# The sample group's attention, moved to other places of the order written out by hand

## The chip, the cores and the metric

The kernel runs on one core of one Trainium2 chip. The metric is the time on the device in microseconds; the median of three runs of the kernel before is compared with that of the changed kernel.

## The reference, cut to what matters

Two groups of tokens go through the same two layers: a prompt of 512 tokens and 8 samples of one token each, which attend to cached keys and values. All is float32. The second layer's mixer is the attention that the change touches:

```python
def dilated_branch(q, span_k, span_v, idx, valid, bias):
    kg, vg = take(span_k, idx), take(span_v, idx)
    logits = einsum('bqhd,bqkhd->bqhk', q, kg) * SCALE + bias
    logits = where(valid, logits, NEG)
    m = max(logits); e = exp(logits - m); s = sum(e)
    return einsum('bqhk,bqkhd->bqhd', e / s, vg), m + log(s)

# 3 groups (window, dilation): (128, 1), (512, 4), (2048, 16); 8 heads of 64
q, k, v = rmsnorm(h @ w_qkv ...)          # per group
out = merge_groups(outs, lses)            # softmax over the groups' lse
x = x + out @ attn_w_out
new_cache = [stack([k, v]) per group]     # for the prompt, and for the samples
```

Merging by the lse is the same as one softmax over the keys of all three groups, and so the kernel computes it.

## The kernel before, in words

**Stages.** In order: short convolution, gated feed-forward (FFN) of layer 0, then QKV projection with the attention (`S_QKV`, some 600 to 915 us in the trace), the output projection with the rest of the attention (`S_WO`, "the tail" here, to 969 us), and the FFN of layer 1. Every product is done as three products of float32r parts (`hh`, `hl` by `wh`, `wl`), a chunk of 128 output columns at a time, in `products` (L1528): for each of 8 values of `k` it issues six matmuls of 260 columns. Each weight chunk is loaded by SP into one of four slots `wraw`, its high part is taken by ACT (`split_hi`, L715) and its low part by DVE (`split_lo`, L1030).

**The engines' orders are written out by hand.** Every engine has its own list, and semaphores tie them. The projection has 36 chunks: 9 (`c` = 0 to 8) for each of 4 pairs of heads (`p`). From pair 1 on, a pair's chunks carry the attention of the pair before, `p - 1`. The prompt's work there is split in units `n` of one class of positions (4 a pair): `unit_logits` (into bank `M`, L1701, and into `B0`, `B1`, L1711), `unit_max` on DVE (L1252, L1256), exp on ACT (L880), `unit_transpose` on PE, three copies on ACT (`pt_copies`, L891 to L894; each increments `pt_kept`), `unit_values` on PE (L1738, L1743). From pair 1 on `products` has one accumulator, so a chunk waits (`free_acc`) until DVE has read the chunk before (`tile_out`, or `part_residual` in the tail).

**The samples' attention** of a pair runs beside it. SP writes the new query rows to DRAM (L523) and reads them back broadcast (`query_rows`, L501) beside the cached keys (`cache_rows`, L493). DVE multiplies and sums them in three groups (`key_products` L1350, `key_sums` L1356); PE turns the sums into logits (`sample_logits`, L1787, L1793); DVE takes the maximum (`sample_max`, L1361, L1362); ACT exponentiates (`sample_exp`); DVE scales (`sample_norm`); PE transposes (`sample_probs`); DVE copies (`sample_pts`, L1374, L1375); PE multiplies by the cached values (`sample_values`, L1815: six instructions for each of the 8 samples, with 2 columns each); ACT and DVE take the result (`sample_y`, L943, L1382). `samp_v` is incremented after the last sample; SP waits for it before it overwrites the values with the next pair's keys, as `skv` is shared. In pairs 0 to 2 all of `sample_values` stands inside chunk 8, one sample ahead of each `k`.

**SP's list.** In chunk `cc` it runs `sample_loads(p - 1, c)`, at `c == 8` the table of biases, and then `weights(cc + 6)`, which waits until the slot's last chunk is split. `pair_rows_out` writes the prompt's new keys and values of a pair in nine DMAs (L512, L516).

**The tail.** Four units of the last pair run around eight chunks of the output projection, `part_products(0)` to `(7)`; for `j` = 0 to 3 PE has: `unit_transpose`, the next `unit_logits`, `part_products(2j + 2)`, `unit_values`, `part_products(2j + 3)`. Then come the last `sample_probs`, `sample_values` and the last quarter of the projection (L1907).

Functions that the diff touches, and what calls them:

Of the kernel before, what the change touches and what calls it, by code (L numbers as in the profile page):

```python
# [26 lines left out]
DK = D // P  # L27
# [116 lines left out]
def build(nc, x_prompt, x_sample, state_sc, cache1, cache4, cache16, state_ffn, norm_mix, norm_ffn, sc_w_in,  # L144
# [10 lines left out]
    with ExitStack() as ctx:  # L155
# [248 lines left out]
        def _(sp):  # L404
# [124 lines left out]
            def sample_loads(ps, c):  # L529

                if c == 0:
# [6 lines left out]
                    query_rows(ps, 0, skv[:, 1], skv_in[1])  # L538
                elif c == 2:
# [18 lines left out]
                elif c == 6:  # L558
                    pair_rows_out(ps)
# [141 lines left out]
        def _(act):  # L701
# [279 lines left out]
            sample_y(p - 1, B0)  # L981
            pair_y(p - 1)
            keep_kv(p, 2)
            for j in range(NCLS):
                exp_unit(n0 + j, 0)
# [3 lines left out]
                if j == 3:  # L989
                    sample_exp(p)  # L990
# [31 lines left out]
        def _(dve):  # L1022
# [372 lines left out]
            for cc in range(9 * NP_):  # L1395
# [4 lines left out]
                if p and c == 8:  # L1400
                    sample_pts(p - 1, B0)
# [28 lines left out]
                if p and c == 7:  # L1430
                    sample_norm(p - 1)
                if p >= 2 and c == 0:
                    sample_y(p - 2, B0)
# [15 lines left out]
            for j in range(NCLS):  # L1449
# [3 lines left out]
                if j == 0:  # L1453
                    keep_rows(p)
                part_residual(2 * j)
                unit_scale(n)
                unit_inv(n)
                if j == 3:
                    sample_max(p, M[:, 0])
# [3 lines left out]
                if j:  # L1463
                    unit_o(n - 1, N[:, 1])
                splits(S_WO, 0, 2 * j)
                if j == 3:
                    sample_norm(p)
                part_residual(2 * j + 1)
                if j == 3:
                    sample_pts(p, M[:, 0])  # L1470
                splits(S_WO, 0, 2 * j + 1)
                if j < 3:
                    key_products(p, j)
                    key_sums(p, j)
            unit_o(n0 + 3, N[:, 1])
# [36 lines left out]
        def _(pe):  # L1512
# [179 lines left out]
            def unit_logits(n, between=None):  # L1692
# [4 lines left out]
                last = n > (NP_ - 1) * NCLS  # L1697
                if n and not last:
                    pe.wait_ge(pt_kept, 3 * n)
# [7 lines left out]
                if last:  # L1707
                    pe.wait_ge(pt_kept, 3 * n - 1)
# [111 lines left out]
            for cc in range(9 * NP_):  # L1820
# [17 lines left out]
                if p and c == 8:  # L1838
                    sample_probs(p - 1, B0)
# [9 lines left out]
                if p and c == 6:  # L1849
                    pe.wait_ge(row_kept, p)  # L1850
                    sample_logits(p - 1, B0)

# [3 lines left out]
                elif p and c == 8:  # L1856
                    inserts = {k: (lambda b=k, ps=p - 1: sample_values(ps, B0, b, b + 1)) for k in range(DK)}
# [12 lines left out]
            query_row_transpose(p)  # L1870
            n_read(NP_, 1)
# [9 lines left out]
            for j in range(NCLS):  # L1881
                unit_transpose(n0 + j, N)
                if j < 3:
                    unit_logits(n0 + j + 1)
                    part_products(2 * j + 2)
                    if j == 2:
# [86 lines left out]
```

## Time and profile before

| | us |
|---|---|
| median of 3 runs | 1373.34 |
| the three runs | 1370.7, 1373.34, 1373.74 |
| the profiled execution | 1373.74 |
| its span | 1372.2 |
| TensorE matmul busy (PE) | 1344.0, 98% |
| weight load busy (PEld) | 1307.5, 95% |
| VectorE busy (DVE) | 726.6, 53% |
| ScalarE busy (ACT) | 528.1, 38% |
| mean granted TensorE clock | 0.994 |

The span is what the profile covers, 1.54 us less than the execution's time. Busy shares are averages over all stages. Times in rows are in us from the span's start. PE, DVE and ACT are TensorE, VectorE and ScalarE; SPq is the queue of SyncE, whose rows are DMAs issued. A row of the timeline gives start, length, engine, line, operation, output<-input, count, and in square brackets the idle time ahead of it with what ended it.

### The profile page before, as it was taken

What the parts mean: (1) busy time and instruction counts of PE and PEld (TensorE: products, weight loads), DVE (VectorE), ACT (ScalarE), POOL (GpSimd) and SP (SyncE); (2) the same over time, 40 slices, a digit from 0 to 9 for tenths busy, and PEclk for the clock granted to TensorE, in tenths of its full rate; (3) what the DMA queues carried; (4) which work ended last, traced back from release to release, by engine and by line L of the source; (5) the groups of instructions that cost most, each with busy time, mean ns of one, the idle gap of its engine ahead of it and who ended that gap; (6) DMA issues with size and microseconds to landing.
All of it is one profiled execution on the core that took longest, in us unless ns stands there. A gap on an engine that the chain in (4) does not pass through costs nothing.

```text
span 1372.2 us, 27663 instructions
## 1 busy us (share of the span) xinstructions
PE 1344.0 (98%) x11153; PEld 1307.5 (95%) x11153; DVE 726.6 (53%) x1170; ACT 528.1 (38%) x839; POOL 21.1 (2%) x50
## 2 busy tenths in 40 slices
PE   6999999999999999999999999999999999999998
PEld 5999999999999999999989998888899999999998
DVE  4655566555555533344555645648665555553222
ACT  4322234333333322333454544546443333332121
POOL 0000000000000000000000000000000000000000
PEclk9999999999999999999999999999899999999999
DMA  6345534664445445533665445439235443444331
GB/s 176 93 134 170 158 96 155 205 178 122 132 132 178 113 134 167 160 108 120 195 184 162 149 135 158 144 122 268 55 108 167 138 153 107 158 142 152 107 91 63
DMA packets 256585, 195.16 MB, mean 142 GB/s; under 512 B 6581, under 2 KB 250789, under 8 KB 255362
## 3 DMA queue, kind: packets, MB, share of 16 engines
q1 hardware_dynamic: 253528, 139.17, 35.9%
q0 software_dynamic: 1792, 54.43, 11.0%
q8 instruction: 53, 0.87, 0.3%
q10 hardware_dynamic: 1194, 0.54, 0.1%
q14 instruction: 18, 0.15, 0.0%
HBM read 186.60 MB, written 65.21 MB: 184 GB/s over the span
## 4 chain that ended last, share of the span: by engine, by line
PE 88%; DVE 4%; DMA 3%; issue 2%; SPq 1%; ACT 1%; DVEq 0%
PE acc L1528 78%; PE acc L1556 2%; DMA skv<-new_rows 2%; PE N L1751 1%; PE acc L1815 1%; PE M L1517 1%; DVE wl L1030 1%; PE N L1517 1%; DMA new_rows<-row_q 1%; PE M L1701 1%; DMA wraw<-in_sc_w_in_dram 1%; PE M L1815 1%; PE acc L1517 1%; DVE big L1252 0%; PE M L1556 0%
## 5 line engine op out<-in xcount | busy, mean ns | idle before, releaser
L1528 PE MATMUL acc<-hh,wh 128*128 128x260 f32 x2288 | 467.4, 285 | 2.5 <-DVEq L1304 1.3
L1528 PE MATMUL acc<-hh,wl 128*128 128x260 f32 x2288 | 461.8, 283 | 0.0
L1528 PE MATMUL acc<-hl,wh 128*128 128x260 f32 x2288 | 460.6, 283 | 0.0
L715 ACT ACTIVATE wh<-wraw 128x1024 fp32r<-128x1024 f32 (+1 forms) x212 | 220.5, 1040 | 600.1 <-PE acc L1528 580.7
L1528 PEld LDWEIGHTS acc<-hh,wh 128*128 128x128 f32 x2288 | 353.4, 189 | 6.0 <-DVEq L1304 2.1
L1528 PEld LDWEIGHTS acc<-hh,wl 128*128 128x128 f32 x2288 | 352.9, 189 | 0.0
L1528 PEld LDWEIGHTS acc<-hl,wh 128*128 128x128 f32 x2288 | 352.0, 188 | 0.0
L1030 DVE TENSOR_TENSOR wl<-wraw,wh 128x1024 fp32r<-128x1024 f32 (+1 forms) x212 | 254.2, 1199 | 172.3 <-ACT wh L715 168.8
L1528 PE MATMUL acc<-yh,wh 128*128 128x260 f32 x848 | 172.8, 285 | 1.5 <-DVE x L1440 1.5
L1528 PE MATMUL acc<-yl,wh 128*128 128x260 f32 x848 | 170.9, 283 | 0.0
L1528 PE MATMUL acc<-yh,wl 128*128 128x260 f32 x848 | 170.8, 283 | 0.0
L1528 PEld LDWEIGHTS acc<-yh,wh 128*128 128x128 f32 x848 | 130.9, 189 | 2.9 <-DVE x L1440 1.9
L1528 PEld LDWEIGHTS acc<-yl,wh 128*128 128x128 f32 x848 | 131.3, 189 | 0.0
L1528 PEld LDWEIGHTS acc<-yh,wl 128*128 128x128 f32 x848 | 130.9, 189 | 0.0
L1194 DVE TENSOR_TENSOR u<-acc,r 128x512 f32<-128x512 f32 x44 | 30.4, 692 | 120.4 <-PE acc L1528 119.2
L814 ACT ACTIVATE sv<-cv 128x536 f32<-128x536 f32 x44 | 28.7, 652 | 73.6 <-DVE cv L1073 73.6
L1064 DVE TENSOR_TENSOR x<-acc,x 128x520 f32<-128x520 f32 (+1 forms) x24 | 16.8, 699 | 63.0 <-PE acc L1528 60.3
L1202 DVE TENSOR_TENSOR t<-sv,r 128x512 f32<-128x512 f32 x44 | 30.5, 693 | 31.6 <-ACT sv L814 31.6
L1071 DVE SCALAR_TENSOR_TENSOR cv<-u,params,cv 128x536 f32<-128x536 f32 x52 | 40.4, 777 | 10.1 <-ACT cv L754 7.5
L880 ACT ACTIVATE big<-big,small 128x768 f32<-128x768 f32 x32 | 30.0, 938 | 36.9 <-DVE small L1256 35.6
L1073 DVE SCALAR_TENSOR_TENSOR cv<-u,params,cv 128x536 f32<-128x536 f32 x52 | 40.4, 776 | 6.5 <-DVE cv L1071 0.3
L1283 DVE TENSOR_TENSOR big<-acc,r 128x512 f32<-128x512 f32 x24 | 16.6, 690 | 47.8 <-PE acc L1528 47.8
(218 smaller groups left out, 1109.1 us busy)
## 6 DMA issues: line engine op xcount, KB each, us to landing
out_dram<-in_cache_kv_d_dram POOLq DMA_DIRECT2D x24, 1364.0 KB, 6.2
wraw<-in_ffn_w_gate_dram SPq DMA_DIRECT2D x44, 512.0 KB, 3.9
wraw<-in_ffn_w_up_dram SPq DMA_DIRECT2D x44, 512.0 KB, 3.9
wraw<-in_attn_w_qkv_dram SPq DMA_DIRECT2D x36, 512.0 KB, 3.9
out_dram<-in_cache_kv_d_dram POOLq DMA_DIRECT2D x8, 2044.0 KB, 8.4
wraw<-in_ffn_w_down_dram SPq DMA_DIRECT2D x32, 448.0 KB, 3.8
wraw<-in_sc_w_in_dram SPq DMA_DIRECT2D x24, 512.0 KB, 3.8
wraw<-in_ffn_w_down_dram SPq DMA_DIRECT2D x16, 512.0 KB, 4.0
```

What stands on the lines that cost most here:

```text
L715: nc.scalar.activation(wh[c % 2][:, 0:k], wraw[:, c % 4, 0:k], ACT.Copy).then_inc(hi_done, 1)
L814: nc.scalar.activation(sv[:], cv[:], ACT.Silu).then_inc(silu_ready, 1)
L880: nc.scalar.activation(lg[h2], lg[h2], ACT.Exp, bias=small[:, 8 * h2 + 1:8 * h2 + 2], scale=-1.0, accum_out=small[:, 8 * h2 + 2:8 * h2 + 3 ...
L1030: V.tensor_tensor(wl[c % 2][:, 0:k], wraw[:, c % 4, 0:k], wh[c % 2][:, 0:k].bitcast(F32), ALU.subtract).then_inc(split_done, 1)
L1071: ch.after(V.scalar_tensor_tensor(out=cv[:], in0=u[:, 1:1 + CO], scalar=params[:, bass.ds(f + w1, 1)], in1=cv[:], op0=ALU.mult, op1=ALU.add))
L1073: V.scalar_tensor_tensor(out=cv[:], in0=u[:, 2:2 + CO], scalar=params[:, bass.ds(f + w2, 1)], in1=cv[:], op0=ALU.mult, op1=ALU.add).then_i ...
L1194: V.tensor_tensor(u_prompt, acc[:, 0, :, 0:HP], prompt(r), ALU.mult)
L1202: V.tensor_tensor(prompt(t1), conv_prompt(sv), prompt(r), ALU.mult)
L1517: return T.transpose(out, in_, ident[0:k, 0:k])
L1528: ins = T.matmul(acc[:, par, h2, 0:HALF], w[c % 2][:, k, :], a[:, k0 + k, h2, :], start=(first and k == 0 and n == 0), stop=(last and k == ...
L1556: ins = T.matmul(dst[:, h2, 0:HALF], w[c % 2][:, k, :], a[:, k, h2, :], start=(first and n == 0), stop=(last and n == 2))
L1815: ins = T.matmul(bank[:, OUT][:, 2 * b:2 * b + 2], sval(ps, g)[0:n, b, :], pts[0:n, g, 2 * b:2 * b + 2], start=(g == 0), stop=(g == NG - 1))
```

## The change

It changes only the order of things on each engine; no instruction is added or removed, except that the waits move.

```diff
# SP, sample_loads
+                elif c == 1:
+                    pair_rows_out(ps)
                 elif c == 2:
...
-                elif c == 6:
-                    pair_rows_out(ps)
# ACT, tail
             keep_queries(p, M[:, 0])
-            sample_y(p - 1, B0)
             pair_y(p - 1)
             keep_kv(p, 2)
+            sample_y(p - 1, B0)
             for j in range(NCLS):
+                if j == 3:
+                    sample_exp(p)
                 exp_unit(n0 + j, 0)
                 step(S_WO, 0, 2 * j)
                 exp_unit(n0 + j, 1)
                 scale_unit(n0 + j)
-                if j == 3:
-                    sample_exp(p)
# DVE, chunks
                 if cc:
                     tile_out(cc - 1)
-                if p and c == 8:
-                    sample_pts(p - 1, B0)
...
                 if c in SUMS and p >= SUMS[c][0]:
                     normalise(p - SUMS[c][0], SUMS[c][1])
...
                     sample_norm(p - 1)
+                if p and c == 8:
+                    sample_pts(p - 1, B0)
# DVE, tail
+                if j == 3:
+                    sample_norm(p)
                 part_residual(2 * j)
                 unit_scale(n)
                 unit_inv(n)
+                splits(S_WO, 0, 2 * j)
+                if j:
+                    unit_o(n - 1, N[:, 1])
                 if j == 3:
-                    sample_max(p, M[:, 0])
                     dve.wait_ge(wo3_hi, 1)
                     dve.wait_ge(kv_out, 16 * 9 * p)
                     V.tensor_tensor(wo_l, wo_raw, wo_h.bitcast(F32), ALU.subtract).then_inc(wo3_lo, 1)
-                if j:
-                    unit_o(n - 1, N[:, 1])
-                splits(S_WO, 0, 2 * j)
-                if j == 3:
-                    sample_norm(p)
                 part_residual(2 * j + 1)
-                if j == 3:
-                    sample_pts(p, M[:, 0])
                 splits(S_WO, 0, 2 * j + 1)
                 if j < 3:
                     key_products(p, j)
                     key_sums(p, j)
+                if j == 2:
+                    sample_max(p, N[:, 0])
+                if j == 3:
+                    sample_pts(p, M[:, 0])
# PE, unit_logits
-                last = n > (NP_ - 1) * NCLS
-                if n and not last:
+                if n:
                     pe.wait_ge(pt_kept, 3 * n)
...
                 if between:
                     between()
-                if last:
-                    pe.wait_ge(pt_kept, 3 * n - 1)
# PE, chunks
-                if p and c == 8:
-                    sample_probs(p - 1, B0)
                 if p and c and c % 2 == 0:
                     unit_transpose(n, M)
...
                     sample_logits(p - 1, B0)
+                if p and c == 8:
+                    sample_probs(p - 1, B0)
...
                 elif p and c == 8:
-                    inserts = {k: (lambda b=k, ps=p - 1: sample_values(ps, B0, b, b + 1)) for k in range(DK)}
+                    inserts = {k: (lambda b=k - 4, ps=p - 1: sample_values(ps, B0, b, b + 1)) for k in range(4, 8)}
+                elif p >= 2 and c == 0:
+                    inserts = {k: (lambda b=k + 4, ps=p - 2: sample_values(ps, B0, b, b + 1)) for k in range(4)}
# PE, tail
             query_row_transpose(p)
+            sample_values(p - 1, B0, 4, NS)
             n_read(NP_, 1)
             kv_transpose(p, 2)
...
             for j in range(NCLS):
+                if j == 3:
+                    pe.wait_ge(samp_m, NP_)
                 unit_transpose(n0 + j, N)
                 if j < 3:
                     unit_logits(n0 + j + 1)
                     part_products(2 * j + 2)
+                    unit_values(n0 + j, N[:, 1])
                     if j == 2:
-                        pe.wait_ge(neg_ready, 8 * NP_)
-                        sample_logits(p, M[:, 0])
-                    unit_values(n0 + j, N[:, 1])
+                        sample_logits(p, N[:, 0])
                     part_products(2 * j + 3)
```

## Rows read from the trace of the kernel before

**Rows 1.** The page: each engine's busy time, share of the span, instructions.
```profile
PE 1344.0 (98%) x11153; PEld 1307.5 (95%) x11153; DVE 726.6 (53%) x1170; ACT 528.1 (38%) x839; POOL 21.1 (2%) x50
```

**Rows 2.** Timeline of PE, chunk 8 of pair 1: samples 0 and 1.
```profile
728.75 0.73 PE L1815 MATMUL acc<-cv,skv 128*128 128x2 f32 x6
...
730.14 0.72 PE L1815 MATMUL acc<-cv,skv 128*128 128x2 f32 x6
```

**Rows 3.** Chain that ended last, chunk 0 of pair 2: its 48 products.
```profile
742.22 5.77 PE acc L1528 x48
```

**Rows 4.** Timeline of SP's queue, pairs 1 to 3.
```profile
667.73 5.95 SPq L409 DMA_DIRECT2D wraw<-in_attn_w_qkv_dram  x2
...
674.34 0.42 SPq L501 DMA_DIRECT2D skv<-new_rows  x1
...
710.17 0.63 SPq L512 DMA_DIRECT2D out_dram<-big  x1
710.84 5.29 SPq L516 DMA_DIRECT2D out_dram<-big  x8
...
742.56 0.37 SPq L409 DMA_DIRECT2D wraw<-in_attn_w_qkv_dram  x1
...
834.63 0.34 SPq L501 DMA_DIRECT2D skv<-new_rows  x1
...
884.74 3.24 SPq L512 DMA_DIRECT2D out_dram<-big  x1
```

**Rows 5.** Timeline of DVE: key products of pairs 1 and 3, normalise of chunk 8.
```profile
679.59 1.23 DVE L1350 TENSOR_TENSOR skv<-skv 128x1024 f32<-128x1024 f32 x1 [2.86 <-DMA skv<-new_rows]
...
731.42 0.21 DVE L1322 SCALAR_TENSOR_TENSOR samp<-big,gq 128x8 f32<-128x8 f32 x1
...
843.31 1.23 DVE L1350 TENSOR_TENSOR skv<-skv 128x1024 f32<-128x1024 f32 x1 [2.85 <-DMA skv<-new_rows]
```

**Rows 6.** Waits of PE, 600 to 1000 us: total, times, longest.
```profile
PE N L1517 <- ACT big L902: 1.5, 3, 0.9
```

**Rows 7.** Timeline of PE, first logits of the tail.
```profile
918.97 1.13 PE L1701 MATMUL M<-big 64*128 64x512 f32 x4 [0.20 <-DVE yl L1382]
```

**Rows 8.** Timeline of ACT in the tail.
```profile
914.62 0.52 ACT L715 ACTIVATE wh<-wraw 128x384 fp32r<-128x384 f32 x1 [9.12 <-PE acc L1528]
...
918.81 1.02 ACT L915 ACTIVATE big<-N 128x1024 f32<-128x1024 f32 x1 [0.90 <-PE N L1517]
...
928.42 0.59 ACT L894 ACTIVATE big<-N 128x512 f32<-128x512 f32 x1
```

**Rows 9.** Timeline of PE, first unit of the tail's loop.
```profile
927.82 1.13 PE L1701 MATMUL M<-big 64*128 64x512 f32 x4
...
932.17 0.61 PE L1743 MATMUL N<-big 128*64 128x64 f32 x16
```

**Rows 10.** Timeline of DVE, the tail's loop.
```profile
932.36 0.70 DVE L1440 TENSOR_TENSOR x<-acc,x 128x520 f32<-128x520 f32 x1
...
948.01 0.68 DVE L1252 CUSTOM_DVE_ANT_0 big<-M,big 128x512 f32<-128x512 f32 x1
...
953.98 0.46 DVE L1361 TENSOR_SCALAR u<-M 16x323 f32<-16x323 f32 x1
...
956.23 1.21 DVE L1030 TENSOR_TENSOR wl<-wraw,wh 128x1024 fp32r<-128x1024 f32 x1
```

**Rows 11.** Timeline of PE, last unit: samples' logits, part_products(7), samples' values.
```profile
950.42 0.39 PE L1787 MATMUL M<-y,newh 32*16 32x128 f32 x2 [0.73 <-DVE small L1256]
...
953.77 0.81 PE L1528 MATMUL acc<-yh,wh 128*128 128x260 f32 x2
...
959.14 2.84 PE L1815 MATMUL M<-cv,held 128*128 128x2 f32 x24 [0.36 <-DVE cv L1375]
...
962.99 5.28 PE L1815 MATMUL M<-cv,held 128*128 128x2 f32 x24
```

**Rows 12.** Stretches: busy times of PE, PEld, DVE, ACT, POOL, then granted clock, DMA.
```profile
964.00:966.00 2.00, 2.00 (x11) 2.00 (x11) 0.69 (x1) 0.15 (x1) 0.00 (x0) 0.50 0.61 147
```

## The prediction

> **What bounds the kernel now.** The head of the page comes first: TensorE is busy in 1344.0 of 1372.2 us, 98%, DVE in 53% and ACT in 38% [rows 1]. The change adds and removes no instruction, so all it can do is to open or close gaps on TensorE, or to alter its clock. Then the waits of TensorE between 600 and 1000 us: they are short, and the largest, 1.5 us in three places, are for the root mean square that follows DVE's work in chunk 3 of each pair [rows 6]. So there is little to win, and much to lose wherever TensorE is made to wait for DVE, ACT or a load. Then the timelines of SP and DVE, to find what is already late [rows 4, 5], and those of all engines in the tail, where a unit follows another with next to no slack [rows 8 to 11].
>
> **The chunks.** Six instructions of `sample_values` and one `k` of products repeat every 1.39 us [rows 2]; 48 products alone take 5.77, 0.72 for a `k` [rows 3]; so one sample costs 0.67. Moving four samples from chunk 8 to the next pair's chunk 0 shortens the one by 2.7 us and lengthens the other by as much: nothing for TensorE.
>
> *`sample_pts` later.* DVE now does it behind `normalise`, which in pair 1 ends at 731.63 [rows 5]; two copies of 0.2 follow: 731.9. The four products ahead of the first sample start at 728.75, the place of sample 0 before [rows 2], and take 2.9: 731.6. TensorE waits 0.25 in each of three pairs: **+0.75**. If ACT's work moves forward with the earlier transposes it is 0.
>
> *`samp_v` later.* In pairs 2 and 3 SP reached this wait at 742.93, behind a weight load [rows 4], when the samples had been done for 3 us. Now chunk 0 starts at 742.22 - 2.67 = 739.55, and sample 7 is done behind three periods of 1.39 and one sample: 744.4. The key and query loads start 1.5 us later.
>
> *`pair_rows_out` in chunk 1.* SP takes 0.63 + 5.29, to 716.13, for the nine DMAs [rows 4]. Before, SP was waiting there: its two weight loads span 667.73 to 673.68 and the query rows of group 1 are issued at 674.34 [rows 4]. Now the nine stand between the two loads: 667.73 + 0.4 + 5.96 + 0.4 = 674.5 instead of 673.68, 0.8 late, and the bytes of the nine are ahead in the same queue; I take 1.0. That these rows decide is seen in DVE: `key_products` starts at 679.59 after 2.86 us of waiting for them, behind it in DVE's list are `tile_out` (which frees the accumulator), `unit_max`, the split and `normalise`, and TensorE waits at the end of that chain [rows 5, 6]. So each us that they land later is a us of TensorE.
>
> Pair 1 has only this: +1.0. In pair 3 the first query rows are issued at 834.63 and awaited by DVE until 843.31 [rows 4, 5]; they come 1.5 later, which covers the 1.0 of the second rows: +1.5. Pair 2 has slack for the first rows, but its load now starts behind GpSimd's cache copy as in pair 3: I take +1.5 too. Together **+4.0**. Bounds: 0 if the loads' slack swallows all; upwards, a DMA of the nine took 3.24 instead of 0.63 beside a cache copy [rows 4], 2.6 more in each pair, so +10.
>
> By the Trainium skill ("DMA: Bandwidth & Descriptors", section "Queues, rings and completion order") each DMA engine takes the descriptors of one issuing engine's queue in ring order. That speaks against the new place of the nine, and is the mechanism of rival 2.
>
> **Into the tail.** TensorE now does four samples ahead of `kv_transpose`: 24 instructions in 2.84 us [rows 11], against 2.67 saved in chunk 8. Before, some 2.7 us of gaps lay between the last chunk and the first logits at 918.97 [rows 7], which this fills. But ACT's `sample_y` is now behind `keep_kv`, 1.02 long [rows 8], which waits for `kv_transpose`, and the logits wait for `sample_y` of both engines. From the end of chunk 8, 914.6 (ACT's next instruction starts at 914.62 [rows 8]) - 2.67 = 911.9: 2.15 of sums, values and the query transpose, 2.84 of samples, 0.95 of transposes: 917.85; then 1.02 and some 0.35 on ACT, 0.35 on DVE, and the semaphores: 919.6 instead of 918.97 [rows 7, 8]: **+0.6**.
>
> **Units 0 and 1 of the tail.** The logits into `M` now wait for all three copies of `pt_copies`. The third ends at 929.01 [rows 8]; the logits started at 927.82 [rows 9]: 1.25 us later, with the rest of the logits right behind. Of this 0.35 was a wait anyway, since TensorE had finished the values at 932.78 and the residual on DVE, 932.36 + 0.70, freed the accumulator at 933.06 [rows 9, 10]. 0.9 for each of two units: **+1.8**. Bounds: 0 if DVE, not TensorE, is last; 2.5 if nothing was spare.
>
> **Unit 2, and what is queued behind `sample_max`.** This is the largest term. The logits of the samples no longer wait for `neg_ready` (0.73 [rows 11]), and this wins back the 1.25 of the unit: after them TensorE stands where `part_products(7)` started before, at 953.8 in the old times [rows 11]. But `part_products(7)` needs `part_residual(6)`, and in DVE's list `sample_max` now stands ahead of `unit_max` of unit 3, and that ahead of the residual. Before, DVE ran `unit_max` at 948.01 [rows 10], under `part_products(6)`. Now, behind the logits: maximum 0.95 (0.46 and as much again), `unit_max` of two heads 2.3 (0.68, 0.48 and two reads, twice; 948.01 to 950.28), `sample_norm` 0.5, residual 0.7 [rows 10], with semaphores 4.6 us in which TensorE has nothing: `part_products(7)` starts at 958.4.
>
> Behind that residual DVE still has, ahead of `sample_pts`: scale and reciprocals 0.9, split 1.21, `unit_o` 0.37, `wo_l` 1.2, residual 0.7, split 1.21, and the copies 0.35 (split and residual as in [rows 10]): 964.3. The products and transposes of TensorE (2.4 + 1.7) lie under it. The first value matmuls start at 964.3 instead of 959.14 [rows 11]: **+5.2** at full clock. Bounds: from below 0, if the wait is somehow covered; nothing else can cover it, as all of TensorE's list behind it needs the accumulator.
>
> **The clock.** 24 sample matmuls took 2.84 us at 959.14 and 5.28 at 962.99 [rows 11], and in that stretch the granted clock was 0.50, 1.2 GHz, behind a stretch of two-column matmuls [rows 12]. The new 4.6 us gap and the wait for `sample_pts` make it likely that the first 24 run at 1.2 GHz as well (+2.4), and the transposes and values ahead of and between them (+0.9). I take somewhat over half: **+1.9**, between 0 and +3.3; a fall at the new samples ahead of the tail would add 1.5.
>
> The Trainium skill ("TensorE: Matmul & The Clock Gate", Part 1) puts it so: "the default state is throttled, and activity releases the throttle." By that rule the long gap costs its full clock price; it is rival 1.
>
> **Sum.** 0.75 + 4.0 + 0.6 + 1.8 + 5.2 + 1.9 = 14.25. The profiled execution took 1373.74: 1388.0; the median of the runs is 0.4 lower: **1387.5 us**.
>
> **Rivals.**
> 1. The clock stays at 1.2 GHz from the gap to the end of the samples, and falls once more at the new samples ahead of the tail: 1.4 + 1.5 above the forecast, 1390.5. For it the 0.50 [rows 12], against it the dense products in the gap's wake. 0.15.
> 2. The nine output DMAs hold the query rows up by their whole transfer, some 3.3 us a pair instead of 1.0: +7 over the forecast's term, 1394.5. For it that DVE waits for exactly these rows [rows 5]; against it that nine issues of 0.65 us spread the bytes. 0.12.
> 3. The loads are hidden: DVE's list has room in chunks 1 and 2, and the term of 4.0 is 0. 1383.5. Against it the wait of 2.86 [rows 5]. 0.15.
> 4. Faster: the clock. If the activity around the samples' logits, which no longer have a gap ahead, keeps 2.4 GHz to the end, the second 24 matmuls give 2.4 back, the output projection behind them about 1.6, the stretch around the logits 1.6 and the lost gap 0.7: 6.3 less. It decides only where the other terms come to less than 6, so `part_residual(6)` must not be late: 1371. 0.04. With the chain of DVE half hidden beside it the two cancel, 1373: 0.03.
> 5. The forecast: 0.51.
>
> **Range and chances.** 1380 to 1394 takes in the forecast, rivals 1 and 3 and part of 2, and the bounds of the clock. A measurement tells 0.2%, 2.7 us, from no change. Faster 0.04, within 0.03, slower 0.93.
>
> **What would show it.** In the profile after: a wait of TensorE of about 4.5 us on DVE's residual (L1440's line) ahead of the last but one products; one of 1.5 to 2 us on the copies of `sample_pts`; logits of units 1 to 3 that start behind the third copy, and a period of the tail's units of 9.85 us instead of 8.95; `key_products` in chunk 2 starting about 1 us later against TensorE's chunks; a granted clock of 0.5 around and behind the long wait. A gap of under 2 us at `part_residual(6)` would show the main step wrong; query rows that land as before, the load term; and a full clock through the samples, the last.

## The result: 1.6% slower, and the profile after

The changed kernel takes 1395.05 us (median of four runs, 1393.7 to 1395.93), the kernel before 1373.05 in the same comparison (four runs): 1.0163 times as long, with an interval of 1.0145 to 1.018. The forecast was 1387.5, within 1380 to 1394: the sign is right, and the time is 1 us above the range.

The profiled execution took 1394.49 us, 20.75 more than before's 1373.74. The head of the page after gives its span, and the busy time, share and count of matmuls and of weight loads:

```profile
span 1392.9 us, 27664 instructions
...
PE 1348.9 (97%) x11153; PEld 1312.0 (94%) x11153; DVE 727.9 (52%) x1170; ACT 528.3 (38%) x839; POOL 21.2 (2%) x50
```

The page counts 4.9 us more of busy TensorE than [rows 1] with the same work; the other 15.8 of the span's 20.7 are gaps. Products are one line further down in the changed file (L1529 for L1528). The waits of TensorE from 600 to 1000 us name them. The columns are the total us, how often, and the longest:

```profile
PE acc L1529 <- DVEq L1304: 10.3, 4, 5.4
PE acc L1529 <- DVE x L1440: 5.2, 2, 4.4
PE M L1701 <- ACT big L894: 3.5, 3, 1.2
PE M L1701 <- DVE yl L1382: 1.7, 1, 1.7
...
PE M L1813 <- DVE cv L1375: 1.0, 1, 1.0
```

Before, no group of waits here came to more than 1.5 us in all [rows 6], and the longest single wait was 1.0; now two groups on DVE hold single waits of 5.4 and 4.4 us. To place all 20.7 us, I follow one landmark through both traces, ACT's first copy of a pair's queries (`row_q<-M`), which stands in chunk 0 of each pair and ahead of the tail:

| stretch | before | after | more | forecast |
|---|---|---|---|---|
| up to pair 1 | 655.54 | 655.21 | -0.3 | 0 |
| pair 1 | 86.72 | 86.38 | 2.3 | 1.25 |
| pair 2 | 85.75 | 93.21 | 7.5 | 1.75 |
| pair 3 | 88.76 | 89.85 | 1.1 | 1.75 |
| tail: to the first key product | 10.92 | 16.18 | 2.6 | 0.6 |
| to the third (units 0 and 1) | 17.94 | 19.62 | 1.7 | 1.8 |
| to the first value matmul (unit 2) | 13.51 | 18.89 | 5.4 | 5.2 |
| from there to the end | 413.06 | 413.56 | 0.5 | 1.9 |
| sum | | | 20.7 | 14.25 |

In the changed kernel the chunk 8 ahead of the landmark holds four samples fewer, 2.67 us [rows 2, 3], which now come behind it. In pairs 2 and 3 this cancels, as it moves both ends. Pair 1's interval has only its late end moved, so 2.67 is added to its difference, and taken off that of the tail's first line, where the last four samples now lie.

**Pair 2** is the largest line. The timeline of GpSimd shows a cache copy:

```profile
750.69 0.49 POOL L651 DMA_DIRECT2D out_dram<-in_cache_kv_d_dram  x1 [50.36 <-PE acc L1529]
```

and that of SP what it issued next:

```profile
755.92 0.37 SPq L409 DMA_DIRECT2D wraw<-in_attn_w_qkv_dram  x1
756.34 4.42 SPq L512 DMA_DIRECT2D out_dram<-big  x1
760.79 5.65 SPq L516 DMA_DIRECT2D out_dram<-big  x8
766.49 0.49 SPq L409 DMA_DIRECT2D wraw<-in_attn_w_qkv_dram  x1
767.02 0.67 SPq L527 DMA_DIRECT2D new_rows<-row_kv  x1
767.73 0.42 SPq L501 DMA_DIRECT2D skv<-new_rows  x1
```

L512 and L516 are the nine DMAs of `pair_rows_out`. Their issue, 0.63 + 5.29 us in pair 1 before [rows 4], takes 4.42 + 5.65 here, and the query rows of group 1 (L501) go out at 767.73. What waits for them is DVE, and TensorE behind DVE:

```profile
773.88 1.23 DVE L1350 TENSOR_TENSOR skv<-skv 128x1024 f32<-128x1024 f32 x1 [8.96 <-DMA skv<-new_rows]
775.02 0.68 DVE L1295 TENSOR_TENSOR big<-acc,r 128x512 f32<-128x512 f32 x1
```

The timeline of TensorE over the same stretch:

```profile
775.89 0.80 PE L1529 MATMUL acc<-hh,wh 128*128 128x260 f32 x2 [5.41 <-DVEq L1304]
...
779.96 0.64 PE L1529 MATMUL acc<-hh,wh 128*128 128x260 f32 x2
780.39 0.64 PE L1529 MATMUL acc<-hl,wh 128*128 128x260 f32 x2
...
783.73 0.40 PE L1529 MATMUL acc<-hl,wh 128*128 128x260 f32 x2
783.97 0.40 PE L1529 MATMUL acc<-hh,wl 128*128 128x260 f32 x2
```

DVE has been idle for 8.96 us when the rows land; behind `key_products` (L1350) in its list stand the residual reads (L1295, L1302, L1304) that free the accumulator. TensorE gets it at 775.89, 5.41 us late. A row here is two matmuls, and the rows then follow each other every 0.43 us (779.96, 780.39), later every 0.24 (783.73, 783.97). The windows show why: behind the length stand the busy us (and instructions) of PE, PEld, DVE, ACT and POOL, then the granted clock, the DMA share and GB/s:

```profile
772.00:774.00 2.00, 0.00 (x0) 0.00 (x0) 0.12 (x1) 0.00 (x0) 0.00 (x0) 1.00 0.40 101
774.00:776.00 2.00, 0.11 (x1) 0.11 (x1) 1.81 (x4) 0.00 (x0) 0.00 (x0) 0.64 0.01 3
776.00:778.00 2.00, 2.00 (x9) 2.00 (x10) 1.93 (x7) 0.78 (x1) 0.00 (x0) 0.50 0.00 0
778.00:780.00 2.00, 2.00 (x11) 2.00 (x11) 1.94 (x6) 1.28 (x4) 0.00 (x0) 0.50 0.03 8
780.00:782.00 2.00, 2.00 (x13) 2.00 (x13) 0.52 (x2) 1.45 (x2) 0.00 (x0) 0.65 0.60 179
```

From 776 to 780 the clock is 0.50, that is 1.2 GHz. The chain of waits gives the price:

```profile
775.89 8.48 PE acc L1529 x48
```

48 products took 5.77 us in [rows 3], 8.48 here: 2.7 us for the clock on top of the 5.41 of the wait. Pair 3 has a wait of 3.00 at the same place, but the kernel before had waits in this pair too, 0.62, 1.02 and 0.85, so it loses only 1.1.

How late these rows came is seen where DVE starts on them. DVE in pairs 2 and 3 before:

```profile
765.35 1.23 DVE L1350 TENSOR_TENSOR skv<-skv 128x1024 f32<-128x1024 f32 x1 [2.41 <-DMA skv<-new_rows]
...
854.17 1.23 DVE L1350 TENSOR_TENSOR skv<-skv 128x1024 f32<-128x1024 f32 x1 [5.26 <-DMA skv<-new_rows]
```

and in pairs 1 and 3 after:

```profile
681.55 1.23 DVE L1350 TENSOR_TENSOR skv<-skv 128x1024 f32<-128x1024 f32 x1 [5.15 <-DMA skv<-new_rows]
...
864.68 1.23 DVE L1350 TENSOR_TENSOR skv<-skv 128x1024 f32<-128x1024 f32 x1 [6.55 <-DMA skv<-new_rows]
```

Counted from each pair's landmark, with the 2.67 us of the moved samples taken off in pairs 2 and 3:

| | issued later | from issue to landing, before and after | landed later | the pair lost |
|---|---|---|---|---|
| pair 1 | 0.95 | 5.23, 6.57 | 2.3 | 2.3 |
| pair 2 | 4.8 | 4.37, 6.12 | 6.5 | 7.5 |
| pair 3 | 0.8 | 6.06, 6.31 | 1.05 | 1.1 |

So the rows are late twice: they are issued later, and with the nine DMAs ahead of them in the queue they also take longer to land, 1.3 and 1.75 us in pairs 1 and 2.

**The tail.** The changed order shows in five groups of TensorE (their counterparts are [rows 7], [rows 9] and [rows 11]):

```profile
929.82 2.08 PE L1701 MATMUL M<-big 64*128 64x512 f32 x4 [1.73 <-DVE yl L1382]
...
942.20 1.13 PE L1701 MATMUL M<-big 64*128 64x512 f32 x4 [1.17 <-ACT big L894]
...
973.00 0.80 PE L1529 MATMUL acc<-yh,wh 128*128 128x260 f32 x2 [4.44 <-DVE x L1440]
...
979.34 2.84 PE L1813 MATMUL M<-cv,held 128*128 128x2 f32 x24 [0.99 <-DVE cv L1375]
...
983.38 5.28 PE L1813 MATMUL M<-cv,held 128*128 128x2 f32 x24
```

The first logits of the tail (929.82) waited 1.73 us for DVE's `sample_y`; the logits of unit 1 (942.20) 1.17 for ACT's third copy (L894), as those of units 2 and 3 do; `part_products(7)` (973.00) 4.44 for `part_residual(6)`; the values (979.34) 0.99 for `sample_pts`. The first 24 value matmuls take 2.84 us as before. DVE's rows say what the 4.44 is made of:

```profile
968.60 0.48 DVE L1361 TENSOR_SCALAR u<-N 16x323 f32<-16x323 f32 x1 [5.68 <-PE N L1791]
969.12 0.48 DVE L1362 TENSOR_REDUCE small<-u 16x1 f32<-16x323 f32 x1
969.53 0.67 DVE L1252 CUSTOM_DVE_ANT_0 big<-M,big 128x512 f32<-128x512 f32 x1
...
971.38 0.48 DVE L1256 CUSTOM_DVE_ANT_0 big<-acc,big,small 128x256 f32<-128x256 f32 x1
...
971.97 0.38 DVE L1368 TENSOR_SCALAR cv<-cv,small 16x323 f32<-16x323 f32 x1
972.27 0.68 DVE L1440 TENSOR_TENSOR x<-acc,x 128x520 f32<-128x520 f32 x1
...
979.02 0.18 DVE L1374 COPY cv<-M 128x32 f32<-128x32 f32 x1
```

### The profile page after: what moved, and what is told of

It reads as the page before. It is cut to its first block, busy times and chain, and to the rows that moved or that the text cites. A ratio compares the mean times of both kernels' runs of the same rounds, so it can differ in the third digit from the quotient of the medians.

```text
span 1392.9 us, 27664 instructions
## 1 busy us (share of the span) xinstructions
PE 1348.9 (97%) x11153; PEld 1312.0 (94%) x11153; DVE 727.9 (52%) x1170; ACT 528.3 (38%) x839; POOL 21.2 (2%) x50
## 4 chain that ended last, share of the span: by engine, by line
PE 91%; DVE 2%; SPq 2%; DMA 2%; issue 1%; ACT 1%; DVEq 0%
PE acc L1529 79%; PE acc L1557 2%; DMA skv<-new_rows 1%; PE N L1518 1%; PE N L1749 1%; SPq L516 1%; PE M L1701 1%; PE acc L1813 1%; PE M L1518 1%; PE acc L1518 1%; PE acc L1709 1%; DMA wraw<-in_sc_w_in_dram 1%; PE M L1813 1%; DVE wl L1030 1%; SPq L512 0%
## 5 line engine op out<-in xcount | busy, mean ns | idle before, releaser
L1529 PE MATMUL acc<-hh,wh 128*128 128x260 f32 x2288 | 468.6, 286 | 10.8 <-DVEq L1304 10.3
L1529 PE MATMUL acc<-hh,wl 128*128 128x260 f32 x2288 | 462.7, 284 | 0.0
L1529 PE MATMUL acc<-hl,wh 128*128 128x260 f32 x2288 | 461.8, 283 | 0.0
L1529 PEld LDWEIGHTS acc<-hh,wh 128*128 128x128 f32 x2288 | 355.0, 189 | 14.5 <-DVEq L1304 11.9
L1529 PEld LDWEIGHTS acc<-hh,wl 128*128 128x128 f32 x2288 | 354.2, 189 | 0.0
L1529 PEld LDWEIGHTS acc<-hl,wh 128*128 128x128 f32 x2288 | 353.6, 189 | 0.0
L1529 PE MATMUL acc<-yh,wh 128*128 128x260 f32 x848 | 173.1, 285 | 5.2 <-DVE x L1440 5.2
L1529 PE MATMUL acc<-yh,wl 128*128 128x260 f32 x848 | 171.2, 283 | 0.0
L1529 PE MATMUL acc<-yl,wh 128*128 128x260 f32 x848 | 171.0, 283 | 0.0
L1529 PEld LDWEIGHTS acc<-yh,wh 128*128 128x128 f32 x848 | 131.4, 190 | 6.7 <-DVE x L1440 5.6
L1529 PEld LDWEIGHTS acc<-yl,wh 128*128 128x128 f32 x848 | 131.5, 189 | 0.0
L1529 PEld LDWEIGHTS acc<-yh,wl 128*128 128x128 f32 x848 | 131.3, 189 | 0.0
L1071 DVE SCALAR_TENSOR_TENSOR cv<-u,params,cv 128x536 f32<-128x536 f32 x52 | 40.4, 777 | 10.1 <-ACT cv L754 7.5
```

The lines of the kernel that those rows point to most:

```text
L1071: ch.after(V.scalar_tensor_tensor(out=cv[:], in0=u[:, 1:1 + CO], scalar=params[:, bass.ds(f + w1, 1)], in1=cv[:], op0=ALU.mult, op1=ALU.add))
L1529: ins = T.matmul(acc[:, par, h2, 0:HALF], w[c % 2][:, k, :], a[:, k0 + k, h2, :], start=(first and k == 0 and n == 0), stop=(last and k == ...
```

## The experiments

Fifteen kernels ran. Each median is compared with runs of the kernel before taken beside it on the same chip; those medians lay between 1374.1 and 1375.4. The kernel before scatters there from 1370 to 1379, with 8 of its 111 runs between 1382 and 1388, so a single profile can be off by several us, and the ratios with their intervals carry the verdicts. The ratios are not quotients of the medians; the two differ by up to 0.12%.

**The three parts alone.** The first is only this, in `sample_loads`:

```diff
+                elif c == 1:
+                    pair_rows_out(ps)
...
-                elif c == 6:
-                    pair_rows_out(ps)
```

> The kernel before with one part of the change: the nine output DMAs of pair_rows_out in chunk 1 instead of chunk 6. Theory (the nine delay the query rows of group 1, and a cache copy of GpSimd beside them makes their issue long): TensorE waits in chunk 3 of pairs 1 to 3 for tile_out, some 2 us in pair 1, 4 to 7 in pair 2 with the clock's fall behind the wait, 1 to 2 in pair 3; together +8 to +11 us. Rival (pair 2's long wait comes from samp_v being later, so that the loads meet the cache copy): the first part alone costs under +3 us.

Measured: 1385.84 us against 1374.53, ratio 1.0087 [1.0054, 1.012], **+11.3**. The pairs took 89.48, 93.15 and 88.90 in its profile, against 86.72, 85.75 and 88.76. Pair 2 repeats the changed kernel: an issue of 4.31 us for L512 and a wait of TensorE of 5.21. The forecast was +8 to +11. The move of nine output DMAs is about half of the loss.

The second is the split of the samples: the chunk and `sample_y` edits of the diff, with four samples in chunk 0 and ahead of the tail. Its core:

```diff
-                    inserts = {k: (lambda b=k, ps=p - 1: sample_values(ps, B0, b, b + 1)) for k in range(DK)}
+                    inserts = {k: (lambda b=k - 4, ps=p - 1: sample_values(ps, B0, b, b + 1)) for k in range(4, 8)}
+                elif p >= 2 and c == 0:
+                    inserts = {k: (lambda b=k + 4, ps=p - 2: sample_values(ps, B0, b, b + 1)) for k in range(4)}
```

> The kernel before with another part alone: half of sample_values in the next chunk 0 and in the tail, sample_probs and sample_pts later, sample_y behind keep_kv in the tail. Theory: nothing in the pairs, +0.4 us at the first logits of the tail and about +2 from the clock that falls to 1.2 GHz there: +2 to +3 us. Rival (samp_v later is what delays pair 2): +5 us or more, with a wait in chunk 3 of pair 2.

Measured: 1374.67 against 1374.53, 1.0005 [0.9989, 1.0021]. The tail's entry is as in the changed kernel (10.44 us from `row_q` to `row_kv`, a wait of 1.73, clock 0.50 behind it), a local price of 2.7 us up to the first key product; the total shows none of it, though its interval reaches to +2.9. In this profile pair 3's first key product starts at 840.75, and TensorE's three waits of before's pair 3, 2.5 us together, are missing. The same holds of the later kernel with the split and the old `sample_y`; but the tail alone, which has no split, lacks them too, while three other kernels without it have 2.4 to 3.7 us there. So the split may give this back by its shorter chunk 8, or it is scatter. For scatter speaks that in the two last kernels below, where pair 3 has no such waits, the pairs take 256.14 us with the split (the four samples counted) and 256.05 without. Both forecasts of this kernel, +2 to +3 and +5 or more, missed.

The third is the rest of the tail of the diff, with `unit_logits`; `sample_y` and the samples keep their old places.

> The kernel before with the tail's part alone: logits behind all three copies, the samples' logits in N, sample_max ahead of unit 3's unit_max. Theory: +0.9 for each of units 0 and 1, +4.5 at part_products(7), +1 behind it at sample_pts: +7 us, between +6 and +9. Rival (the chain behind the samples' logits was hidden and the lost time of the changed kernel in the tail is only the clock's): under +4 us.

Measured: 1381.37, 1.0056 [1.0039, 1.0073], **+6.8**. The waits are there: 4.44 at `part_products(7)`, 0.99 at the values, 1.18 at each of three logits. From `row_q` to the first value matmul 49.6 instead of 42.37 us, +7.2, against 1.8 + 5.2 forecast. The three parts sum to 11.3 + 0.1 + 6.8 = 18.2 of the whole's 22.0.

**The nine undone in the changed kernel**, all else as changed:

```diff
-                elif c == 1:
-                    pair_rows_out(ps)
...
+                elif c == 6:
+                    pair_rows_out(ps)
```

> The changed kernel with pair_rows_out back in chunk 6. Theory: 9 to 11 us less than the changed kernel, 1384 to 1386. If the three parts simply add, it is the kernel before plus what the samples' part and the tail's part cost alone. Rival (the parts hide each other): less than 6 us are won.

Measured: 1382.46, 1.0062 [1.0041, 1.0083], +7.9 on the kernel before and so about 14 less than the whole's 22.0, where 9 to 11 were forecast. With the 11.3 of the move alone this brackets its share. In pair 2 of its profile (1388.64 us, 6 above the median) TensorE still waits 2.02 us, now for the first query rows. They were issued at the same place as in the changed kernel, 1.3 us later than before since their loads wait for `samp_v`, but DVE could start on them only 10.7 us after their issue; in the changed kernel and with the split alone it starts 6.4 and 6.3 us after it, without a wait.

**Order or traffic?** The same nine DMAs in chunk 2, behind the chunk's query and key loads:

```diff
                     fresh_rows(ps, 0, skv[:, 0], skv_in[0])
+                    pair_rows_out(ps)
                 elif c == 3:
...
-                elif c == 6:
-                    pair_rows_out(ps)
```

> The kernel before with the nine output DMAs in chunk 2, behind the query rows and keys of group 1 instead of ahead of them: the same bytes within some 12 us of the place in the changed kernel, but nothing waits behind them in SP's list. Theory (their place ahead of the query rows is what costs): within 2 us of the kernel before. Rival (the traffic itself slows the loads around it): +4 us or more.

Measured: 1374.61 against 1374.15, 1.0004 [0.9975, 1.0034]; the pairs 85.93, 86.49 and 88.03. The bytes are the same and move within a chunk of the same place, so it is not the traffic that costs wherever it stands. But here no copy of GpSimd runs beside the nine either: in pair 2 the copy has landed before they start at 764.75, and L512 takes 0.59. That the place ahead of the awaited rows is what costs is shown only together with the two kernels with a later `key_products` below.

**The cache copy.** The nine in chunk 1, and GpSimd's copies two chunks later, by the number that they wait for:

```diff
-b * 24 + (8 + 5 * n)
+b * 24 + (10 + 5 * n)
```

> The kernel of e1 (the nine in chunk 1) with every cache copy of GpSimd started two chunks of products later, so that the copy of 2044 KB of pair 2 no longer starts 6 us ahead of the nine. Theory (pair 2's long wait is the nine beside this copy): the first of the nine takes under 1 us to issue in pair 2 instead of 4.3, the wait of TensorE there falls from 5.2 us to under 2, and the kernel is 3 to 6 us faster than e1, at +5 to +8 over before. Rival (the length of the issue has another cause): the 4.3 us and the 11 us over before stay.

Measured: 1384.51, 1.0065 [1.0033, 1.0098], +10.4, so the total missed the forecast. Pair 2 did as forecast: L512 took 0.60 us and the wait 1.17, and the pair 88.07 instead of 93.15. But another copy, of 1364 KB, now met pair 1. The timeline of this kernel, SP, GpSimd and TensorE in order of time:

```profile
668.70 0.66 SPq L512 DMA_DIRECT2D out_dram<-big  x1
669.41 11.46 SPq L516 DMA_DIRECT2D out_dram<-big  x8
...
671.83 0.49 POOL L651 DMA_DIRECT2D out_dram<-in_cache_kv_d_dram  x1 [35.47 <-PE acc L1528]
...
690.81 0.80 PE L1528 MATMUL acc<-hh,wh 128*128 128x260 f32 x2 [7.95 <-DVEq L1304]
```

The eight issues took 11.46 us and TensorE waited 7.95; pair 1 took 95.37. The collision moved with the copy.

The rows of the other kernels say how much a meeting costs. In pair 2 of the kernel before, L512 also meets a copy, one of 508 KB:

```profile
793.23 0.49 POOL L651 DMA_DIRECT2D out_dram<-in_cache_kv_d_dram  x1 [44.02 <-PE acc L1528]
...
795.93 0.83 SPq L512 DMA_DIRECT2D out_dram<-big  x1
```

| first issue of the nine (L512) | copy beside it | the copy lands after the issue's start | L512 took |
|---|---|---|---|
| before, pair 2 | 508 KB | 0.9 | 0.83 |
| before, pair 3 | 1364 KB | 3.4 | 3.24 |
| after, pair 3 | 1364 KB | 2.4 | 1.84 |
| after, pair 2 | 2044 KB | 5.1 | 4.42 |

In each L512 ends at or up to 0.7 us ahead of the copy's landing (landings counted from the copy's row, 3.6, 6.1, 8.0 and 10.7 us), and in the kernel with the shifted copies the eight issues end at 680.87, with the copy, 9.2 us after its row. It is the rest of the running copy that the issue lasted, not a fixed surcharge. Not every issue beside a copy is held: the weights' issue just ahead of L512 in pair 2 took 0.37.

**Inside the tail.** The third copy's wait alone:

```diff
-                last = n > (NP_ - 1) * NCLS
-                if n and not last:
+                if n:
                     pe.wait_ge(pt_kept, 3 * n)
...
-                if last:
-                    pe.wait_ge(pt_kept, 3 * n - 1)
```

> The kernel before with one wait changed: the tail's logits wait for all three copies of the unit before. Theory: 0.9 us for each of three units, +2.7 us, less what unit 2 has spare ahead of neg_ready, so +1.8 to +2.7. Rival (DVE is last in the tail's units): under +1.

Measured: 1374.7, 0.9999 [0.9973, 1.0026], so the forecast of +1.8 to +2.7 missed. Its profile has the three waits of 1.18 and +1.7 over units 0 and 1; unit 2 gives 1.05 of it back. What is left, 0.65 us, is below what the runs tell.

The order of the samples' work in the tail alone (the ACT, DVE and PE tail edits of the diff without that wait), of which this is the core on DVE:

```diff
-                if j == 3:
-                    sample_max(p, M[:, 0])
...
+                if j == 2:
+                    sample_max(p, N[:, 0])
```

> The kernel before with the tail's other part alone: the samples' logits in N without the wait for neg_ready, sample_max ahead of unit 3's unit_max, sample_pts behind the last split; the logits of the units wait as before. Theory: the wait of TensorE at part_products(7) is again 4 to 4.6 us, and the sum is +4 to +5 us (5.2 less up to 1.2 that unit 2 no longer loses). Rival (the serial chain counts only together with the third copy): under +2.

Measured: 1378.71, 1.0031 [1.0004, 1.0059], +4.6; waits of 4.44 and 0.99. `sample_max` ahead of `unit_max` in DVE's list is the tail's main cost: where the logits go to `N` but DVE keeps its old order (the first kernel of the last group below), the wait of 4.44 is not there.

**Taking DVE's list out of the way.** If TensorE pays for the query rows only since `tile_out` stands behind `key_products`, then moving `key_products(p - 1, 1)` from the end of chunk 2 to chunk 3, behind `unit_inv`, must help before's kernel and make the nine DMAs harmless:

```diff
                     key_sums(p - 1, 0)
-                    key_products(p - 1, 1)
...
                     unit_inv(n)
+                if p and c == 3:
+                    key_products(p - 1, 1)
```

> The kernel before with one step of DVE moved: key_products of group 1 from the end of chunk 2 to chunk 3, behind unit_inv, where DVE waits over 2 us for ACT anyway. Theory (the query rows' late landing reaches TensorE only because tile_out, unit_max and the split stand behind key_products in DVE's list): the waits of TensorE for tile_out in chunk 3 and for the root mean square in chunk 4 go, some 2 to 3 us less than before. Rival (the chain moves on with key_products and nothing is won, as group 2 then comes late): within 1 us.

> The kernel of e9 with the nine output DMAs in chunk 1, as in e1. Theory: the nine are as late for the query rows as in e1, but DVE's list no longer hands it on; pairs 1 and 3 cost nothing, pair 2 at most the part of its delay over 6 us: 0 to +4 us over before, against +11 in e1. Rival (the nine cost by traffic or by the other loads behind them): +8 or more.

Measured: 1370.66 against 1374.16, 0.9976 [0.9963, 0.9989], 3.5 us faster; with the nine in chunk 1 as well, 1370.94, 0.9975 [0.9961, 0.9988]. In the latter SP's issue in pair 2 is late as ever:

```profile
753.81 3.73 SPq L512 DMA_DIRECT2D out_dram<-big  x1
757.59 5.24 SPq L516 DMA_DIRECT2D out_dram<-big  x8
```

and yet TensorE has no wait above 0.54 us from 590 to 915, and the pair takes 85.20. The slow issue is still there, its cost is gone: the 11.3 us of the move alone are a matter of what stands behind the waiting instruction.

**The same move of `key_products` in the changed kernel:**

> The changed kernel whole, with e9's one step of DVE (key_products of group 1 in chunk 3 behind unit_inv). Theory: all that the pairs lost, 10.9 us in the profile, was handed on by DVE's list, and what is left is the tail: +7 to +10 us over before, 1381 to 1384, with no wait of TensorE over 1 us before 915 us. Rival (in the whole change the later samp_v makes the pairs late by itself): +14 or more.

Measured: 1380.86 against 1375.36, 1.0038 [1.0015, 1.0061], +5.5, below the forecast of +7 to +10: of the changed kernel's 22.0 some 16 go with one line moved. A wait of 1.4 us in pair 2 stays, again for the first query rows, on which DVE starts 10.0 us after their issue; the rest is the tail.

**The tail's entry.** The split without this part of it, so that ACT's `sample_y` keeps its old place:

```diff
-            sample_y(p - 1, B0)
             pair_y(p - 1)
             keep_kv(p, 2)
+            sample_y(p - 1, B0)
```

> The kernel of e2 (samples split over two chunks and the tail) with ACT's sample_y of the tail back ahead of pair_y and keep_kv. Theory (sample_y behind keep_kv makes TensorE wait 1.7 us at the tail's first logits, and the clock falls in that stretch): no such wait, first logits 1 to 2 us earlier than in e2, clock at 2.4 GHz; -1 to -3 us against e2. Rival (the 24 two-column matmuls in a row bring the clock down whatever follows): the fall stays, with some 1.5 us of its cost.

Measured: 1373.77, 0.9976 [0.995, 1.0003]. The wait at the first logits is 1.14 instead of 1.73, and the entry 9.87 instead of 10.44 us (8.58 for before with four samples added to it); the clock is 0.50 there all the same, as the rival had it. By the second products of the tail the gain is gone: they start 12.68 us after `row_q`, against 12.70. So the place of `sample_y` is worth 0.6 us at the logits and nothing behind them.

**Towards a better kernel.** The samples' logits into `N` (PE's new place, DVE's old order), and the first weights of the last FFN issued ahead of the last output DMAs of SP, since in the profile of the nine in chunk 2 ACT waited 4.1 and 4.5 us for those weights (1.6 in the kernel before); then the same with the later `key_products`, and with the split on top. The core of the first on PE and SP:

```diff
-                    if j == 2:
-                        pe.wait_ge(neg_ready, 8 * NP_)
-                        sample_logits(p, M[:, 0])
                     unit_values(n0 + j, N[:, 1])
+                    if j == 2:
+                        sample_logits(p, N[:, 0])
...
+                    gate_up(0)
+                    rows_out()
+                    first = 1
```

> The kernel before with two steps of the tail: the samples' logits in N, behind the values and without the wait for neg_ready, but sample_max where it was, behind unit 3's residual; and SP's last output DMAs behind the first four weight loads of layer 1's FFN instead of ahead of them. Theory: no wait at part_products(7), the wait of 0.73 us gone, sample values as early or 1 us earlier, and no more wait of ACT for the FFN's weights, which delayed the tail by up to 5 us in some runs: 1 to 4 us less than before. Rival: the samples' chain on DVE and ACT is last whatever TensorE does, and nothing is won.

> e9 and e11 together. Theory: the gains lie in different stages and add: 3 to 6 us less than before, 1367 to 1371. Rival: under 2 us.

> e12 with the samples' split of e14. Theory: the four samples fill the gaps of some 2.7 us ahead of the tail's first logits: 1 to 2 us less than e12, 1366 to 1369. Rival (sample_pts ahead of the samples in chunk 8, or the clock, takes it back): e12's time or more.

Measured: 1372.65, 0.9985 [0.9964, 1.0006]; **1369.25 against 1374.16, 0.996 [0.9946, 0.9974]**; and 1371.28, 0.9969 [0.9948, 0.999]. The second is the fastest of all kernels here, 4.9 us under the kernel before. The split adds nothing to it: against its own runs of before the third is 4.1 us faster, where 1 to 2 us more than the second's 4.9 were forecast. The first cannot be told from before.

## Why the prediction was wrong

**The step that failed is the term for `pair_rows_out` in chunk 1**: "I take 1.0" for pair 1 and 1.5 for pairs 2 and 3, 4.0 together. With the 0.75 for `sample_pts` the chunks were to cost 4.75; they cost 10.9, and 7.5 of it in pair 2. The nine issues were priced by the one row without a neighbour, 0.63 + 5.29 [rows 4]. The row beside it, 3.24 for the same L512 beside a cache copy, was kept for the upper bound, though the prediction itself has a copy run in pair 2. There the nine met the largest copy: 10.07 us of issue instead of 5.92. The second part that the step lacks is the way from issue to landing, 1.3 and 1.75 us longer in pairs 1 and 2; the prediction named the bytes ahead in the queue and gave them 0.2 us. So the rows landed 2.3, 6.5 and 1.05 us late, where 1.0, 1.5 and 1.5 were forecast. That a us of late rows is a us of TensorE held in pairs 1 and 3 (2.3 and 1.1 lost); in pair 2, 7.5 were lost, with a part that the prediction did not have here: behind the wait of 5.41 us the clock was down, and the next 48 products took 2.7 us more.

The bound was added up wrongly as well: 2.6 more in each of three pairs on top of 4.0 is 11.8, not 10. With it the range would have ended at 1395.3 instead of 1394 and held the result. And pair 3 came close by luck: its 1.5 stood for first query rows that land later, but DVE did not wait for these at all (it starts on them at 849.83 without a wait).

**That the rows decide through DVE's list was right.** The kernels with the later `key_products` show it: with `tile_out` ahead of `key_products` the same late rows cost nothing. The Trainium skill ("Perfetto Trace Analysis", section "Tensor Engine Instruction") states the rule behind it: "ACT/DVE/GPSIMD are strict FIFO". The trace agrees: DVE stands idle for 8.96 us up to 773.88 in front of `key_products`, while the products that it reads next ended at 766.7.

**Rival 2 was nearest in time (1394.5), and only a part of its mechanism is there.** It had the nine transfers' bytes hold up the query rows in every pair, 3.3 us each. From issue to landing the rows took 1.3, 1.75 and 0.25 us longer, so this is some 3.3 us in all. The larger part, in pair 2, is the late issue, and the shifted copies moved it to pair 1.

**`sample_pts` later, 0.75**: not seen. The wait of 0.25 in chunk 8 of each pair is in no profile of a kernel with the split.

**`samp_v` later, 1.5 us**: the delay is there, 1.3 us in pair 2. Waits for the rows behind it appear in two profiles (2.02 us with the nine undone, 1.4 with the later `key_products`), where DVE starts on the rows 10 us and more after their issue, and not with the split alone, where it is 6.3. So the later `samp_v` alone does not make the wait; what lengthened the landing in those two is open.

**Into the tail, 0.6**: 2.6 measured. The first logits start 0.3 late (5.17 us behind `row_q`, less 2.67, against 2.20). The other 2.3 go with the clock: from the first logits to the second products TensorE takes 7.46 us instead of 5.16, with four logits in 2.08 us at 929.82 and in 1.13 at 942.20. The clock stands at 0.50, 1.2 GHz, from 929 to 935 us. It was at 1.00 up to 928, through the moved run of two-column matmuls, and fell in the wait of 1.73 behind it; no run parts the run of matmuls from the wait. The 1.5 for it was named, and given to rival 1.

The windows of this stretch, with the same columns:

```profile
928.00:929.00 1.00, 0.09 (x1) 0.00 (x0) 0.00 (x0) 0.88 (x1) 0.00 (x0) 0.58 0.58 160
929.00:930.00 1.00, 0.18 (x2) 0.19 (x4) 0.33 (x2) 0.38 (x3) 0.00 (x0) 0.50 0.97 292
...
934.00:935.00 1.00, 1.00 (x7) 1.00 (x6) 0.96 (x5) 0.92 (x2) 0.00 (x0) 0.51 1.02 414
935.00:936.00 1.00, 1.00 (x10) 1.00 (x10) 0.38 (x3) 0.11 (x2) 0.00 (x0) 1.00 1.03 364
```

**Units 0 and 1, 1.8**: 1.7 measured, a period of 9.81 against 9.85 forecast. It is a price of these two units: in the third copy's kernel unit 2 gives more than half of it back.

**Unit 2, 5.2**: 5.4, with the wait of 4.44 forecast as 4.6. The chain on DVE was `sample_max`, `unit_max`, `sample_norm`, residual, as listed. The wait for `sample_pts` is 0.99 instead of 1.5 to 2.

**The clock in the samples, 1.9**: 0.2, the longer way from the first 24 value matmuls to the second. The first 24 took 2.84 us as before, the second ran at half speed in both kernels. The clock did fall at the long wait, but the same products of `part_products(7)` ran at the lower clock before the change too. The chain of waits before,

```profile
953.84 3.35 PE acc L1528 x18
```

and after, up to the split that stands ahead of `sample_pts` in DVE's list:

```profile
973.00 3.76 PE acc L1529 x18
976.78 1.07 ACT wh L715
977.88 1.23 DVE wl L1030
```

The 18 products take 2.4 us at full clock. So the fall there was largely paid already, and it was not hidden: the 18 products lie on the chain that ends in the value matmuls. The prediction counted the fall of the clock where it cost next to nothing more and left it out where it cost: 2.7 us in pair 2, 1.8 in pair 3 (48 products in 7.58 us instead of 5.77) and 2.3 at the tail's entry.

**Open.** The medians of the parts alone sum to 18.2 of 22.0. By stretches of their profiles they add up better: the pairs +10.3 with the nine alone, the tail +7.2 with the tail alone and its entry +2.7 with the split, 20.2 of the 20.7. Why the total of the split alone shows no cost, and by what a running copy holds up SP's issue, no run here settles.

## What to carry to other kernels

When a DMA is moved ahead of a load, price its issue by what runs beside it at the new place, here by the rest of the copy that is under way, and not by the undisturbed row; and ask what stands behind the instruction that waits for that load: in this kernel one line moved on DVE (3.5 us faster) made a delay that had cost 11 us worth nothing. A wait of TensorE of 3 us or more cost more than its length here when dense products followed it. Before a fall of the clock is added to a forecast, look whether the same instructions ran at the lower clock already. On a list written by hand, an insert ahead of the step that frees an accumulator can cost more than its length: the samples' steps on DVE take 1.5 us, but they wait for TensorE's logits, `unit_max` behind them waits too, and TensorE lost 4.44.

## What the hardware showed that was not expected

- SP's issue of the nine output DMAs took 5.8 us in pair 1 of the changed kernel, when GpSimd's last copy had landed (0.66 + 5.17), 10.1 in pair 2 beside one of 2044 KB (4.42 + 5.65), 7.5 in pair 3 beside one of 1364 KB (1.84 + 5.62), and 12.1 where the copy began in their midst (0.66 + 11.46), though the copy is on another engine's queue. In the last three the issue that met the copy ended within 0.7 us of its landing.
- Behind a wait of 5.41 us, 48 dense products took 8.48 us instead of 5.77, with a granted clock of 0.50 for 4 us. Behind the wait of 3.00 us in pair 3 they took 7.58. Behind waits of 2.08 us (the nine alone, pair 1) and 2.02 us (the nine undone, pair 2) the clock stayed at 1.00 in the one and was 0.50 from 764 to 766 us in the other.
- At the changed tail's entry TensorE's clock was at 1.00 through 2.7 us of matmuls of two columns and fell to 0.50 in the wait of 1.73 us behind them, then stayed there for 5 us of full work; with a wait of 1.14 us at this place it fell too.
